# Computing the first modulation group tile by tile, and threading the first two pointwise tiles through it

## The chip, the cores and the metric

The kernel runs on one core of a Trainium2 chip. The metric is the time of one execution in microseconds of device time. It is read from three timed runs; beside them stands one profiled execution, whose trace gives all rows below.

## The reference, cut to what matters

The model has two blocks. The change lies at the very start of the first one: two streams of 256 tokens with 1024 features (`ctx` and `x`, here "g = 0 and 1") are normalised, modulated by a vector that depends on the condition `c`, and sent through a pointwise layer with a gate.

```python
sc, scc = silu(c), silu(c_ctx)
mod_l = split(sc @ w_mod[0] + b_mod[0], 6)      # 1024 -> 6 x 1024
mod_c = split(scc @ w_mod[0] + b_mod[0], 6)
hl = rms_norm(xl, norm1_g[0]) * (1 + mod_l[1]) + mod_l[0]
hc = rms_norm(xc, norm1_g[0]) * (1 + mod_c[1]) + mod_c[0]
u = h @ conv_w_pw1                               # 1024 -> 2048
a, gate = split(u, 2)
u = a * sigmoid(gate)                            # then a depthwise convolution ...
```

`mod[0]` is the shift and `mod[1]` the scale: these two, of the first layer, are the "first modulation group". Everything after (the convolution, an MLP, attention, the second block) is not touched.

## The kernel before

**Layout.** Activations lie feature-major: a tile holds 128 features on the partitions and 512 tokens (both streams) in the free dimension; eight such tiles are the 1024 features. `X` is the input, `H` first its squares and then the normalised input, `CH[:, 0]` and `CH[:, 1]` the high and the low part of the modulated input. A pointwise product is made of three fp32r products (high by high, low by high, high by low).

**Weights.** All weights come as panels of 128 x 1024 numbers (512 KB) in one fixed order through a ring of four slots, loaded by the SP queue in order (L489). A panel that TensorE reads as it is ("m" in `FIRST`, the modulation's) gives its slot back when the matmuls have read it (`natives_done`). A panel of a pointwise layer ("s") is split first: ScalarE casts its high part into `WS` (`upper`, L1487), VectorE subtracts to get the low part (`lower`, L2017), and only that gives the slot back (`lowers_ready`). Before load n is issued, SP waits until panel n - 4 has been given back:

```python
if n >= RING:
    native, split = freed(n - RING)
    if native:
        sp.wait_ge(natives_done, native)
    if split:
        sp.wait_ge(lowers_ready, split)
```

**Order of the stream.** Panels are counted from 0 here. Panels 0 to 15 are the first modulation group, 16 to 19 the panels of the first two pointwise output tiles (the two halves that the gate joins) and of the next pair; then modulation panels of the later groups and pointwise panels take turns.

**The first modulation group.** A panel holds 128 rows of `w_mod` and half of the group's 2048 columns. `mod_panel` (L652) multiplies the condition (128 x 32, two columns used) by 512 columns at a time: two matmuls per panel, on two of the four 32-column parts of the array. The sum over the eight row tiles ends only with panel 15. `mod_row` copies the bank to SBUF (L1557), `mod_turned` (L662) turns it so that features lie on partitions, `mod_add` and `gain_shift` (L2137, L1993) add the bias and make the gain.

**The norm.** ScalarE squares `X` (L1454), VectorE adds pairs (L2142), TensorE sums over features (`n0sum`, L679, placed behind panel 5), ScalarE takes the root, VectorE the reciprocal (L1999) and eight products `n0_x` (L2145).

**The first two pointwise tiles.** ScalarE makes the high part of each of the eight input tiles (`pw1_u`, L1573, two instructions per tile), VectorE modulates once more and subtracts (L2155, L2159, `pw1_l`). `first_two` runs all eight input tiles with the high part (L559, L560), and then all eight with the low part (L570). Its last low product frees a `WS` buffer: ScalarE then casts panel 19, VectorE subtracts, SP loads further panels, and the modulation panels of the next group follow.

Each engine runs its instructions in the order of the program; waits are on counting semaphores.

Of the kernel before, what the change touches and what calls it, by code (L numbers as in the profile page):

```python
# [13 lines left out]
P = 128  # L14
# [35 lines left out]
     ("ln_b", KT), ("gqa_q", 1), ("gqa_k", 1), ("norm_g", 128), ("mem_g", KT), ("rw_mu", 14), ("w0", 4), ("a0", 4),  # L50
     ("k_k", 4), ("k_a", 4), ("r_k", 4), ("rw_g", 4), ("rw_b", 4), ("rt_g", 4), ("rt_b", 4), ("dsa_q", 2),
     ("dsa_kv", 1), ("sc_w", 12), ("sc_b", 4)])
CONSTS = [("ident", 128), ("ones", 128), ("eps", 4), ("blk", 128), ("gqa_rot", 128), ("rt_rot", 128), ("gqa_cos", 512),
          ("gqa_sin", 512), ("rt_cos", 256), ("rt_sin", 256), ("rt_decay", 1024), ("rw_mask", 256),
          ("rw_level", 64 * RW_LEVELS), ("eye", 64), ("causal", 384)]
CON_HEAD = 260


def columns(table):
# [10 lines left out]

def first_stream():

    mods, splits = "m" * GROUP_PANELS, "s" * (2 * KT)
    order = mods + splits[:4]
    for n in range(2 * KT - 4):
        order += "m" * (MODS_AT[n + 1] - MODS_AT[n]) + "s"
    return order + "m" * (5 * GROUP_PANELS - MODS_AT[2 * KT - 4]) + "s" * KT
# [11 lines left out]
def constant_arrays():  # L89

    f = np.float32
    p = np.arange(P)
    c = {"ident": np.eye(P, dtype=f), "ones": np.ones((P, P), f)}
    c["blk"] = (p[:, None] // 64 == p[None, :] // 64).astype(f)

    def rotation(half):

        m = np.zeros((P, P), f)
        for i in range(P):
            first = i % (2 * half) < half  # L100
            m[i + half if first else i - half, i] = -1.0 if first else 1.0
        return m

    c["gqa_rot"], c["rt_rot"] = rotation(16), rotation(64)
    pos = np.arange(T)
    inv = (f(10000.0) ** (-np.arange(16, dtype=f) / f(16))).astype(f)
# [12 lines left out]
    rel = pos[None, :] - p[:, None]  # L119
    gammas = [np.log1p(-(2.0 ** (-5.0 - h))) for h in range(4)]  # L120
    c["rt_decay"] = np.concatenate(
        [np.where(rel >= 0, np.exp(np.maximum(rel, 0) * g), 0.0) * 128 ** -0.5 for g in gammas], 1)
    i, j = p[:, None] % RW_C, np.arange(RW_C)[None, :]
    strict, upto = (i < j).astype(f), (i <= j).astype(f)
    c["rw_mask"] = np.concatenate([strict, upto, strict, upto], 1)
    c["eye"] = (i == j).astype(f)
    levels = []
    for n in range(RW_LEVELS):
        w = 1 << n

# [33 lines left out]
def weight_stream(a):  # L164
# [2 lines left out]
    def add(*panels):  # L167
        out.extend(np.asarray(x).reshape(-1, P, D) for x in panels)

    mod = iter(np.concatenate([group_panels(a["w_mod"][0]), group_panels(a["w_mod"][1])]))  # L170
    pw1 = k_panels(a["conv_w_pw1"][0])
    split = iter(np.concatenate([np.stack([pw1[:KT], pw1[KT:]], 1).reshape(-1, P, D), k_panels(a["conv_w_pw2"][0])]))
    for kind in FIRST:
# [110 lines left out]
def build(nc, const, vec, xs, mem, weights, out, plan):  # L284
    with ExitStack() as ctx:
# [40 lines left out]
        def at(key, name):  # L326

            return plan.get((key, name), 1)
# [60 lines left out]
        DWS = chunk[:, 5120:5120 + 2 * TAPS * KT].rearrange("p (a n) -> p a n", a=2)  # L389
        RELU, RELU2 = area(19456, 2, 2 * T), area(20480, 2, 2 * T)  # L390
        MOD_BANK = (6, 5, 6, 0, 6, 0)
        TILE_BANK = (0, 1, 3, 4)
        PW2 = lambda j: ps[:, TILE_BANK[j % 4], :]

# [102 lines left out]
        def _(pe):  # L497
# [144 lines left out]
            def mod_panel(g, q):  # L642

                k, right = q // 2, q % 2
                w = panel()
                if g and q == 0 and MOD_BANK[g] in MOD_BANK[:g]:
                    pe.wait_ge(act_done, at("act", f"mod_row{g - 2}"))
                if (g, q) == (3, 0):
                    pe.wait_ge(dve_done, at("dve", f"glu{KT - 2}"))
                for x in range(2):  # L650
                    rows = slice(32 * (2 * right + x), 32 * (2 * right + x) + 32)
                    ins = pe.matmul(ps[rows, MOD_BANK[g], :], SCP[:, k, :], w[:, x * CHUNK:(x + 1) * CHUNK], start=(k == 0),  # L652
                                    stop=(k == KT - 1), skip_group_check=True)
                used(ins, f"mod{g}")
# [17 lines left out]

            pe.wait_ge(inputs_in[0], 16)
            pe.wait_ge(act_done, at("act", "silu_c"))
            for q in range(6):
                mod_panel(0, q)
            for b in range(4):
                pe.wait_ge(dve_done, at("dve", f"n0_add{b}"))
                ins = pe.matmul(ps[:, 2, :], ones, H[:, 2 * b, :], start=(b == 0), stop=(b == 3))  # L679
            s.step(ins.then_inc(pe_done, 1), "n0sum")  # L680
            for q in range(6, GROUP_PANELS):
                mod_panel(0, q)
            mod_turned(0)

            conv_halves = lambda half, k: CH[:, half, k, :]
            rest = [(g, q) for g in range(1, MOD_GROUPS) for q in range(GROUP_PANELS)]
# [6 lines left out]
            for j in range(KT):  # L693
                if j >= 2:
                    pe.wait_ge(dve_done, at("dve", f"glu{j - 2}"))
                else:
                    pe.wait_ge(act_done, at("act", "n0rms"))
                if j == 0:
                    first_two((ps[:, 0, :], ps[:, 1, :]), (True, True), "pw1", conv_halves)
                    plan["split", "pw1_0_1"] = splits[0]  # L700
                    mod_panels(0, MODS_AT[1])
                    continue
                for q in range(2):
                    split_tile(ps[:, 2 * (j % 2) + q, :], f"pw1_{j}_{q}", True, conv_halves)
                    if (j, q) == (5, 1):
                        mod_turned(1)
                    n = 2 * j + q - 1
                    mod_panels(MODS_AT[n], MODS_AT[n + 1])
# [733 lines left out]
        def _(act):  # L1442
# [109 lines left out]
            def mod_row(g):  # L1552

                act.wait_ge(natives_done, at("native", f"mod{g}"))
                if g >= 2:
                    act.wait_ge(pe_done, at("pe", f"mod_turned{g - 2}"))
                s.step(act.copy(ROWS[:, g % 2, :], ps[:, MOD_BANK[g], :]).then_inc(act_done, 1), f"mod_row{g}")  # L1557

# [3 lines left out]
            act.wait_ge(inputs_in[0], 16)  # L1562
            act.wait_ge(inputs_in[2], 16)
            squares("n0", lambda k: X[:, k, :], lambda k: H[:, k, :], KT)
            rms("n0", 2 * T, D)
            mod_row(0)
            uppers("pw1", 0, 2)
            act.wait_ge(dve_done, at("dve", "n0_gain"))
            for k in range(KT):
                act.wait_ge(dve_done, at("dve", f"n0_x{k}"))  # L1570
                for g in range(2):
                    part = slice(g * T, (g + 1) * T)
                    s.step(act.activation(CH[:, 0, k, part], H[:, k, part], ACT.Identity, bias=MOD[:, k, g:g + 1],  # L1573
                                          scale=GS[:, 0, k, g:g + 1]).then_inc(act_done, 1), f"pw1_u{k}")
# [411 lines left out]
        def _(dve):  # L1986
# [156 lines left out]
            invert("n0", 2 * T)  # L2143
            for k in range(KT):
                s.step(dve.tensor_tensor(H[:, k, :], X[:, k, :], RS[:, 0, :], ALU.mult).then_inc(dve_done, 1), f"n0_x{k}")  # L2145
            mod_add(0)
            dve.wait_ge(dve_done, s.n)
            gain_shift(0, 0, v("norm1", 0, 8), 1)
            plan["dve", "n0_gain"] = s.n
            lowers("pw1", 0, 2)  # L2150
            dve.wait_ge(dve_done, at("dve", "n0_gain"))
            for k in range(KT):
                for g in range(2):
                    part = slice(g * T, (g + 1) * T)
                    s.step(dve.tensor_scalar(CV[:, k, part], H[:, k, part], GS[:, 0, k, g:g + 1], mod(0, 0, k, g), ALU.mult,  # L2155
                                             ALU.add).then_inc(dve_done, 1))
                dve.wait_ge(act_done, at("act", f"pw1_u{k}"))
                dve.wait_ge(dve_done, s.n)
                s.step(dve.tensor_tensor(CH[:, 1, k, :], CV[:, k, :], CH[:, 0, k, :].bitcast(F32), ALU.subtract).then_inc(dve_done, 1),  # L2159
                       f"pw1_l{k}")  # L2160
# [734 lines left out]
```

## Time and profile before

| what | us |
|---|---|
| median of three timed runs | 2346.66 |
| lowest, highest | 2345.87, 2347.04 |
| profiled execution, its time | 2338.7 |
| profiled execution, its span | 2336.9 |

The span runs from the first to the last recorded instruction; the time of that execution is 1.8 us longer. The profiled execution is some 8 us shorter than the median of the timed runs. The share of the granted TensorE clock over the whole span is 0.982.

### The profile page before, as it was taken

To read this page: it belongs to the slowest core of one execution; us is meant where nothing else is said; L and a number is where in the kernel's file an instruction comes from. 1 tells how busy PE (TensorE), PEld (TensorE's weight loads), DVE (VectorE), ACT (ScalarE), POOL (GpSimd) and SP (SyncE) were. 2 spreads that over 40 slices of the span, in tenths; PEclk is the share of its full clock that TensorE was granted. 3 is DMA by queue.
4 is the path that set the end of the run, shared out by engine and by line. 5 is a ranking of instruction groups with operands and counts; after the bars stand their busy time and mean duration, and the time that the engine had idled before them with its cause. 6 is when DMAs were issued, how large, how long until landed. Compare 5 with 4: busy or idle time off the path is not lost.

```text
span 2336.9 us, 39241 instructions
## 1 busy us (share of the span) xinstructions
PE 2207.7 (94%) x15820; PEld 1931.0 (83%) x15820; DVE 1503.0 (64%) x2404; ACT 923.8 (40%) x1438; POOL 42.0 (2%) x37
## 2 busy tenths in 40 slices
PE   6999889999989989999999979999999999899997
PEld 2655668888767789999999878789989999688997
DVE  4789664544456765576677874576686676656666
ACT  3224532222234744444344442343454343344443
POOL 0000000000003000000002000000000000000000
PEclk8999999999999999999999998999999999999999
DMA  7768222222222145545544301345545553133553
GB/s 286 262 255 308 84 72 100 90 92 98 91 81 82 54 154 180 183 169 180 188 163 163 118 29 48 107 171 180 182 152 185 184 172 129 61 135 129 187 179 118
DMA packets 93556, 338.88 MB, mean 145 GB/s; under 512 B 10224, under 2 KB 12400, under 8 KB 93168
## 3 DMA queue, kind: packets, MB, share of 16 engines
q1 hardware_dynamic: 92096, 331.84, 40.8%
q10 hardware_dynamic: 1328, 5.21, 0.6%
q8 instruction: 91, 1.49, 0.3%
q14 instruction: 41, 0.34, 0.0%
HBM read 335.96 MB, written 1.05 MB: 144 GB/s over the span
## 4 chain that ended last, share of the span: by engine, by line
PE 86%; DVE 7%; ACT 3%; DMA 2%; issue 1%; SPq 0%; DVEq 0%; ACTq 0%
PE ps L547 21%; PE ps L549 21%; PE ps L548 21%; PE ps L949 2%; PE ps L652 2%; DMA ring<-weights 2%; PE ps L559 1%; PE ps L1207 1%; PE ps L570 1%; DVE WS L2017 1%; PE ps L560 1%; PE ps L1029 1%; DVE RS L2418 1%; PE ps L722 1%; PE ps L897 1%
## 5 line engine op out<-in xcount | busy, mean ns | idle before, releaser
L2017 DVE TENSOR_TENSOR WS<-ring,WS 128x1024 fp32r<-128x1024 f32 x484 | 594.8, 1232 | 380.4 <-ACT WS L1487 378.8
L1487 ACT CAST WS<-ring 128x1024 fp32r<-128x1024 f32 x484 | 504.1, 1044 | 595.5 <-PE ps L549 490.9
L547 PE MATMUL ps<-HS,WS 128*128 128x256 f32 x1968 | 559.7, 284 | 2.5 <-DVE WS L2017 2.5
L549 PE MATMUL ps<-HS,WS 128*128 128x256 f32 x1968 | 556.8, 283 | 0.0
L548 PE MATMUL ps<-HS,WS 128*128 128x256 f32 x1928 | 545.6, 283 | 0.0
L547 PEld LDWEIGHTS ps<-HS,WS 128*128 128x128 f32 x1968 | 377.6, 192 | 4.8 <-DVE WS L2017 3.8
L549 PEld LDWEIGHTS ps<-HS,WS 128*128 128x128 f32 x1968 | 377.6, 192 | 0.0
L548 PEld LDWEIGHTS ps<-HS,WS 128*128 128x128 f32 x1928 | 370.1, 192 | 1.0 <-issue 1.0
L547 PE MATMUL ps<-HTS,WS 128*128 128x256 f32 x960 | 272.3, 284 | 2.4 <-DVE HTS L2097 1.6
L548 PE MATMUL ps<-HTS,WS 128*128 128x256 f32 x960 | 271.7, 283 | 0.0
L549 PE MATMUL ps<-HTS,WS 128*128 128x256 f32 x960 | 271.6, 283 | 0.0
L547 PEld LDWEIGHTS ps<-HTS,WS 128*128 128x128 f32 x960 | 184.2, 192 | 3.8 <-DVE HTS L2097 2.4
L548 PEld LDWEIGHTS ps<-HTS,WS 128*128 128x128 f32 x960 | 184.3, 192 | 0.0
L549 PEld LDWEIGHTS ps<-HTS,WS 128*128 128x128 f32 x960 | 184.3, 192 | 0.0
L547 PE MATMUL ps<-CH,WS 128*128 128x512 f32 (+1 forms) x464 | 178.6, 385 | 0.4 <-DVE WS L2017 0.4
L549 PE MATMUL ps<-CH,WS 128*128 128x512 f32 (+1 forms) x464 | 176.2, 380 | 0.0
L548 PE MATMUL ps<-CH,WS 128*128 128x512 f32 (+1 forms) x464 | 176.2, 380 | 0.0
L2181 DVE SCALAR_TENSOR_TENSOR arena<-arena,vecs 128x512 f32<-128x512 f32 x191 | 127.8, 744 | 0.0
L547 PEld LDWEIGHTS ps<-CH,WS 128*128 128x128 f32 x464 | 87.2, 188 | 31.0 <-issue 12.2
L1529 ACT ACTIVATE arena<-arena 128x256 f32<-128x256 f32 x88 | 36.8, 418 | 191.6 <-DVE arena L2082 191.6
L548 PE MATMUL ps<-HID,WS 128*128 128x512 f32 (+1 forms) x296 | 112.5, 380 | 0.0
L2126 DVE SCALAR_TENSOR_TENSOR X<-ps,MOD,X 128x256 f32<-128x256 f32 x96 | 42.0, 478 | 100.5 <-PE ps L549 100.5
(415 smaller groups left out, 3113.5 us busy)
## 6 DMA issues: line engine op xcount, KB each, us to landing
ring<-weights SPq DMA_DIRECT2D x630, 512.0 KB, 3.3
X<-xs ACTq DMA_DIRECT2D x1, 2048.0 KB, 8.7
con<-const ACTq DMA_DIRECT2D x1, 2016.0 KB, 9.4
X<-mem ACTq DMA_DIRECT2D x1, 1024.0 KB, 5.6
y<-X SPq DMA_DIRECT2D x4, 256.0 KB, 2.2
vecs<-vec SPq DMA_DIRECT2D x1, 311.5 KB, 7.4
con<-const SPq DMA_DIRECT2D x1, 130.0 KB, 8.5
```

The lines of the kernel that those rows point to most:

```text
L547: pe.matmul(dst, w[0][:, cut], upper, start=first, stop=False, skip_group_check=True)
L548: pe.matmul(dst, w[0][:, cut], lower, start=False, stop=False, skip_group_check=True)
L549: return pe.matmul(dst, w[1][:, cut], upper, start=False, stop=last, skip_group_check=True)
L559: pe.matmul(dst, w[0][:, cut], halves(0, k), start=(start and k == 0), stop=False, skip_group_check=True)
L560: pe.matmul(dst, w[1][:, cut], halves(0, k), start=False, stop=False, skip_group_check=True)
L652: ins = pe.matmul(ps[rows, MOD_BANK[g], :], SCP[:, k, :], w[:, x * CHUNK:(x + 1) * CHUNK], start=(k == 0), stop=(k == KT - 1), skip_group_ ...
L949: ins = pe.matmul(ACC(k), w[:, k * P:(k + 1) * P], src(r), start=(r == 0 and k % 2 == 0), stop=(r == tiles - 1), skip_group_check=True)
L1487: act.copy(WS[:, split % HALVES, 0, :], ring[:, panel % RING, :]).then_inc(uppers_ready, 1)
L1529: s.step(act.activation(HS[:, t % 2, :], SGT[:, t % 2, :], func).then_inc(act_done, 1))
L2017: dve.tensor_tensor(WS[:, split % HALVES, 1, :], ring[:, panel % RING, :], WS[:, split % HALVES, 0, :].bitcast(F32), ALU.subtract).then_in ...
L2126: s.step(dve.scalar_tensor_tensor(out=X[:, k, g * T:(g + 1) * T], in0=src, scalar=gate, in1=X[:, k, g * T:(g + 1) * T], op0=ALU.mult, op1= ...
L2181: ins = dve.scalar_tensor_tensor(out=cv(j), in0=src, scalar=w, in1=cv(j), op0=ALU.mult, op1=ALU.add)
```

## The change

The first group's weights are laid out in another way: one panel now holds the shift columns (or the scale columns) of one feature tile for all eight row tiles. Two panels thus give the complete shift and scale of 128 features, and the group becomes eight separate steps k = 0 to 7, each of two panels.

- `head_mods(k)`: sixteen matmuls of 128 columns (eight per panel) in place of two of 512 per panel. The eight row tiles go to the four 32-column parts of the array, two into each, so the four partial sums lie on four groups of 32 partitions.
- `head_row(k)`: ScalarE copies the 128 x 256 result to SBUF; eight copies in place of one of 128 x 512.
- `head_turned(k)`: two matmuls with a new constant `pick`, which adds the four parts and turns them; sixteen in place of four.
- `head_gain(k)`: VectorE adds the bias and makes the gain of one tile; eight pairs of small instructions in place of one.
- The panels of the first pointwise pair move forward in the stream: from 16 and 17 to places 6 and 7. Their `uppers` still follow the root on ScalarE, their `lowers` follow the eight `n0_x` on VectorE, now ahead of the gains.
- TensorE does `head_mods` 0 to 2, `n0sum`, `head_mods` 3 and 4, and then one loop over the eight input tiles: turn tile k, (after k = 1, 3 and 6) one more `head_mods`, the high products of tile k - 1, the low products of tile k - 2.

The core of the diff:

```diff
-    mods, splits = "m" * GROUP_PANELS, "s" * (2 * KT)
-    order = mods + splits[:4]
+    order = "m" * 6 + "ss" + "m" * (GROUP_PANELS - 6) + "ss"
...
+            def head_mods(k):
+                if k >= 2:
+                    pe.wait_ge(act_done, at("act", f"head_row{k - 2}"))
+                for x in range(2):
+                    w = panel()
+                    for half in range(2):
+                        for quarter in range(4):
+                            n, rows = 2 * quarter + half, slice(32 * quarter, 32 * quarter + 32)
+                            ins = pe.matmul(ps[rows, 6 - k % 2, x * P:(x + 1) * P], SCP[:, n, :], w[:, n * P:(n + 1) * P],
+                                            start=(half == 0), stop=(half == 1), skip_group_check=True)
+                    used(ins, f"head{k}")
...
-            for q in range(6, GROUP_PANELS):
-                mod_panel(0, q)
-            mod_turned(0)
+            head_mods(3)
+            head_mods(4)
...
-                    first_two((ps[:, 0, :], ps[:, 1, :]), (True, True), "pw1", conv_halves)
+                    for k in range(KT):
+                        head_turned(k)
+                        if k in (1, 3):
+                            head_mods(5 + k // 2)
+                        if k >= 1:
+                            high(k - 1)
+                        if k >= 2:
+                            low(k - 2)
+                        if k == KT - 2:
+                            head_mods(KT - 1)
+                    high(KT - 1)
+                    low(KT - 2)
+                    low(KT - 1)
...
             for k in range(KT):
-                act.wait_ge(dve_done, at("dve", f"n0_x{k}"))
+                if k in (1, 3):
+                    head_row(5 + k // 2)
+                if k == KT - 1:
+                    head_row(k)
+                act.wait_ge(dve_done, at("dve", f"n0_gain{k}"))
...
-            mod_add(0)
-            dve.wait_ge(dve_done, s.n)
-            gain_shift(0, 0, v("norm1", 0, 8), 1)
-            plan["dve", "n0_gain"] = s.n
             lowers("pw1", 0, 2)
...
+            head_gain(0)
             for k in range(KT):
+                if k + 1 < KT:
+                    head_gain(k + 1)
```

`high(k)` has four matmuls of 512 columns and waits for `pw1_u{k}`, `low(k)` has two and waits for `pw1_l{k}`. The constant table grows by the two columns of `pick`.

## Rows read from the trace of the kernel before

**Rows 1.** Page, part 4: share of the chain by engine.
```profile
PE 86%; DVE 7%; ACT 3%; DMA 2%; issue 1%; SPq 0%; DVEq 0%; ACTq 0%
```

**Rows 2.** Chain of waits, 0 to 160 us: start, us, what.
```profile
25.02 6.35 DMA ring<-weights
...
34.61 5.10 DMA ring<-weights
...
40.68 1.59 ACT CH L1573 x3
...
43.06 0.43 PE ps L560
...
51.32 3.52 PE ps L570 x15
54.92 1.05 ACT WS L1487
56.06 1.24 DVE WS L2017
...
58.27 5.77 DMA ring<-weights
64.08 1.05 PE ps L652 x4
```

**Rows 3.** Timeline, 16 to 31 us: start, us, instruction, idle before.
```profile
16.32 1.05 PE L652 MATMUL ps<-ring,arena 128*32 128x512 f32 x4 [0.42 <-DMA ring<-weights]
...
18.45 1.05 PE L652 MATMUL ps<-ring,arena 128*32 128x512 f32 x4 [1.07 <-DMA ring<-weights]
...
19.43 3.70 PE L679 MATMUL ps<-H,con 128*128 128x512 f32 x8
...
27.28 4.90 DVE L2145 TENSOR_TENSOR H<-X,RS 128x512 f32<-128x512 f32 x8
...
27.57 3.19 PE L652 MATMUL ps<-ring,arena 128*32 128x512 f32 x8 [2.20 <-DMA ring<-weights]
```

**Rows 4.** Timeline of the SP queue, 24 to 42 us.
```profile
24.16 1.75 SPq L489 DMA_DIRECT2D ring<-weights  x4
...
40.13 0.33 SPq L489 DMA_DIRECT2D ring<-weights  x1
```

**Rows 5.** Timeline, 36 to 49 us.
```profile
36.34 0.58 ACT L1557 COPY arena<-ps 128x512 f32<-128x512 f32 x1 [12.48 <-PE ps L652]
...
36.98 1.06 PE L662 MATMUL ps<-con,arena 128*128 128x8 f32 x8 [0.68 <-ACT arena L1557]
...
38.08 0.19 DVE L2137 TENSOR_TENSOR MOD<-ps,vecs 128x32 f32<-128x32 f32 x1 [5.89 <-PE ps L662]
38.30 0.17 DVE L1993 SCALAR_TENSOR_TENSOR GS<-MOD,vecs 128x16 f32<-128x16 f32 x1
38.81 1.23 DVE L2017 TENSOR_TENSOR WS<-ring,WS 128x1024 fp32r<-128x1024 f32 x1 [0.34 <-ACT WS L1487]
...
43.29 0.34 ACTq L1576 DMA_DIRECT2D con<-const  x1
43.40 0.73 DVE L2155 TENSOR_SCALAR arena<-H,GS,MOD 128x256 f32<-128x256 f32 x2
43.65 5.02 ACT L1573 ACTIVATE CH<-H,MOD,GS 128x256 fp32r<-128x256 f32 x10
...
44.24 0.69 DVE L2159 TENSOR_TENSOR CH<-arena,CH 128x512 fp32r<-128x512 f32 x1
```

**Rows 6.** Groups by line and shape, 1366 to 1372 us: busy, mean ns.
```profile
L1197 PE MATMUL ps<-arena 64*64 64x128 f32 x128 | 3.7, 271 | 0.7 <-ACT arena L1809 0.7
```

**Rows 7.** Timeline, 54.9 to 56 us.
```profile
54.99 0.16 PEld L652 LDWEIGHTS ps<-ring,arena 128*32 128x32 f32 x8 [0.37 <-issue]
54.99 1.07 PE L652 MATMUL ps<-ring,arena 128*32 128x512 f32 x8
```

**Rows 8.** Busy time by stretch; the last three columns are granted clock, DMA share and GB/s.
```profile
30.00:32.00 2.00, 1.35 (x4) 0.19 (x4) 2.00 (x4) 0.00 (x0) 0.00 (x0) 0.50 0.97 371
...
40.00:42.00 2.00, 0.00 (x0) 0.00 (x0) 1.23 (x3) 2.00 (x4) 0.00 (x0) 0.50 0.95 326
42.00:44.00 2.00, 1.71 (x4) 1.46 (x5) 1.89 (x6) 2.00 (x5) 0.00 (x0) 0.50 0.80 281
44.00:46.00 2.00, 2.00 (x7) 1.59 (x7) 1.79 (x5) 2.00 (x5) 0.00 (x0) 0.69 1.01 338
```

More of the change, by code:

```diff
@@ L52 @@
      ("dsa_kv", 1), ("sc_w", 12), ("sc_b", 4)])
-CONSTS = [("ident", 128), ("ones", 128), ("eps", 4), ("blk", 128), ("gqa_rot", 128), ("rt_rot", 128), ("gqa_cos", 512),
+CONSTS = [("ident", 128), ("ones", 128), ("eps", 4), ("pick", 2), ("blk", 128), ("gqa_rot", 128), ("rt_rot", 128), ("gqa_cos", 512),
           ("gqa_sin", 512), ("rt_cos", 256), ("rt_sin", 256), ("rt_decay", 1024), ("rw_mask", 256),
           ("rw_level", 64 * RW_LEVELS), ("eye", 64), ("causal", 384)]
-CON_HEAD = 260
+CON_HEAD = 262
 def columns(table):
@@ L93, in constant_arrays @@
     c = {"ident": np.eye(P, dtype=f), "ones": np.ones((P, P), f)}
+    c["pick"] = (p[:, None] % 32 == np.arange(2)[None, :]).astype(f)
     c["blk"] = (p[:, None] // 64 == p[None, :] // 64).astype(f)
@@ L168, in add @@
         out.extend(np.asarray(x).reshape(-1, P, D) for x in panels)
-    mod = iter(np.concatenate([group_panels(a["w_mod"][0]), group_panels(a["w_mod"][1])]))
+    head = k_panels(a["w_mod"][0][:, :2 * D])
+    head = np.stack([head[:KT], head[KT:]], 1).reshape(-1, P, D)
+    mod = iter(np.concatenate([head, group_panels(a["w_mod"][0][:, 2 * D:]), group_panels(a["w_mod"][1])]))
     pw1 = k_panels(a["conv_w_pw1"][0])
@@ L391, in build @@
         MOD_BANK = (6, 5, 6, 0, 6, 0)
+        HEAD_ROW = lambda k: area(9728 + 256 * k if k < 4 else 20480 + 256 * (k - 4), 2, P)
         TILE_BANK = (0, 1, 3, 4)
@@ L645, in mod_panel @@
                 w = panel()
-                if g and q == 0 and MOD_BANK[g] in MOD_BANK[:g]:
+                if g >= 4 and q == 0:
                     pe.wait_ge(act_done, at("act", f"mod_row{g - 2}"))
@@ L674, in _, with head_turned @@
             pe.wait_ge(act_done, at("act", "silu_c"))
-            for q in range(6):
-                mod_panel(0, q)
+            def head_mods(k):
[9 more added lines that the diff above has]
+                    used(ins, f"head{k}")
+            def head_turned(k):
+                pe.wait_ge(act_done, at("act", f"head_row{k}"))
+                if k:
+                    pe.wait_ge(dve_done, at("dve", f"head_mod{k - 1}"))
+                for x in range(2):
+                    ins = pe.matmul(ps[:, 7, 4 * k + 2 * x:4 * k + 2 * x + 2], HEAD_ROW(k)[:, x, :], c("pick"), start=True, stop=True,
+                                    skip_group_check=True)
+                s.step(ins.then_inc(pe_done, 1), f"head_turned{k}")
+            for k in range(3):
+                head_mods(k)
             for b in range(4):
@@ L680, in _ @@
             s.step(ins.then_inc(pe_done, 1), "n0sum")
-            for q in range(6, GROUP_PANELS):
-                mod_panel(0, q)
-            mod_turned(0)
+            head_mods(3)
+            head_mods(4)
             conv_halves = lambda half, k: CH[:, half, k, :]
@@ L695, in _, with high, low @@
                     pe.wait_ge(dve_done, at("dve", f"glu{j - 2}"))
-                else:
-                    pe.wait_ge(act_done, at("act", "n0rms"))
                 if j == 0:
-                    first_two((ps[:, 0, :], ps[:, 1, :]), (True, True), "pw1", conv_halves)
+                    ws = split_panel(), split_panel()
+                    def high(k):
+                        pe.wait_ge(act_done, at("act", f"pw1_u{k}"))
+                        for q, w in enumerate(ws):
+                            for half in range(2):
+                                pe.matmul(ps[:, q, :], w[half][:, k * P:(k + 1) * P], CH[:, 0, k, :], start=(k == 0 and half == 0),
+                                          stop=False, skip_group_check=True)
+                    def low(k):
+                        pe.wait_ge(dve_done, at("dve", f"pw1_l{k}"))
+                        for q, w in enumerate(ws):
+                            ins = pe.matmul(ps[:, q, :], w[0][:, k * P:(k + 1) * P], CH[:, 1, k, :], start=False, stop=(k == KT - 1),
+                                            skip_group_check=True)
+                            if k == KT - 1:
+                                ins.then_inc(splits_used, 1)
+                    for k in range(KT):
[11 more added lines that the diff above has]
+                    low(KT - 1)
                     plan["split", "pw1_0_1"] = splits[0]
@@ L1554, in mod_row @@
                 act.wait_ge(natives_done, at("native", f"mod{g}"))
-                if g >= 2:
+                if g >= 3:
                     act.wait_ge(pe_done, at("pe", f"mod_turned{g - 2}"))
@@ L1564, in _, with head_row @@
             squares("n0", lambda k: X[:, k, :], lambda k: H[:, k, :], KT)
+            def head_row(k):
+                act.wait_ge(natives_done, at("native", f"head{k}"))
+                s.step(act.copy(HEAD_ROW(k), ps[:, 6 - k % 2, 0:2 * P].rearrange("p (x c) -> p x c", x=2)).then_inc(act_done, 1), f"head_row{k}")
+            for k in range(3):
+                head_row(k)
             rms("n0", 2 * T, D)
-            mod_row(0)
             uppers("pw1", 0, 2)
-            act.wait_ge(dve_done, at("dve", "n0_gain"))
+            for k in (3, 4):
+                head_row(k)
             for k in range(KT):
-                act.wait_ge(dve_done, at("dve", f"n0_x{k}"))
+                if k in (1, 3):
+                    head_row(5 + k // 2)
+                if k == KT - 1:
+                    head_row(k)
+                act.wait_ge(dve_done, at("dve", f"n0_gain{k}"))
                 for g in range(2):
@@ L2145, in _, with head_gain @@
                 s.step(dve.tensor_tensor(H[:, k, :], X[:, k, :], RS[:, 0, :], ALU.mult).then_inc(dve_done, 1), f"n0_x{k}")
-            mod_add(0)
-            dve.wait_ge(dve_done, s.n)
-            gain_shift(0, 0, v("norm1", 0, 8), 1)
-            plan["dve", "n0_gain"] = s.n
             lowers("pw1", 0, 2)
-            dve.wait_ge(dve_done, at("dve", "n0_gain"))
+            def head_gain(k):
+                dve.wait_ge(pe_done, at("pe", f"head_turned{k}"))
+                both_of = MOD[:, 0:2 * KT, :].rearrange("p (x k) g -> p k x g", x=2)[:, k]
+                bias = v("b_mod", 0, 2 * KT).rearrange("p (x k) -> p k x", x=2)[:, k].unsqueeze(2).to_broadcast([P, 2, 2])
+                turned = ps[:, 7, 4 * k:4 * k + 4].rearrange("p (x g) -> p x g", x=2)
+                s.step(dve.tensor_tensor(both_of, turned, bias, ALU.add).then_inc(dve_done, 1), f"head_mod{k}")
+                dve.wait_ge(dve_done, s.n)
+                s.step(dve.scalar_tensor_tensor(out=GS[:, 0, k, :], in0=MOD[:, KT + k, :], scalar=1.0,
+                                                in1=v("norm1", k).to_broadcast([P, 2]), op0=ALU.add, op1=ALU.mult).then_inc(dve_done, 1),
+                       f"n0_gain{k}")
+            head_gain(0)
             for k in range(KT):
+                if k + 1 < KT:
+                    head_gain(k + 1)
+                dve.wait_ge(dve_done, at("dve", f"n0_gain{k}"))
                 for g in range(2):
```

## Prediction

> **What bounds the kernel now.** I read the page first: the chain that ended last is 86% TensorE [rows 1]. A change to the first 65 us can therefore only move the time by what it moves the moment from which TensorE runs without a break. So I followed the chain through the start [rows 2]. Up to 40 us it is the arrival of panels, with `n0sum` between; then ScalarE's first high part at 40.68; then the 48 products of the first two tiles, which end at 54.92. What follows is a fixed sequence hung on that end: ScalarE casts panel 19 (1.05 us), VectorE subtracts (1.24 us), the ring moves on, panels land, and TensorE starts the next modulation panels at 64.08. From there the chain is TensorE's up to 160 us. Call E the end of the first two tiles: before, E = 54.92, and 64.08 is E + 9.16. As long as this sequence stays, the change is worth what it does to E.
>
> Last I read the timelines for what each step costs [rows 3 to 7] and the granted clock [rows 8].
>
> **The change part by part.**
>
> *Before the norm.* The order up to `n0sum` is the same: six panels, then the sum. TensorE waited 0.42 and 1.07 us for the last two of these [rows 3]. The new steps may be through a panel sooner, give slots back sooner, and win at most these 1.5 us; they may win nothing if the clock, at half for the first panels, rises later. I take 0.75. VectorE's `n0_x` then end at 27.28 + 4.90 - 0.75 = 31.4 (bounds 30.7 to 32.2).
>
> *The ring.* This is what speaks most against the change. The two split panels now sit at places 6 and 7, so loads 10 and 11 wait for their `lowers`, and everything behind them on the SP queue waits too. The `lowers` stand behind the eight `n0_x` on VectorE. At 1.23 us each [rows 5] they end at 32.7 and 33.9. Before, loads 10 to 13 were issued from 24.16 on, and the first was in use at 27.57, 3.4 us later [rows 3, 4]. Now load 10 is usable at about 32.7 + 3.4 = 36.1 and load 11 at 37.3. TensorE has nothing in the 11 us or so between `head_mods(3)` and these: `head_mods(4)` stands in its order ahead of the first turning, so the first turning waits although its own panels came long ago. `head_mods(4)` ends at about 38.4 (bounds 37.7 and 39.5). Before, all sixteen panels were through at 36.3, when `mod_row` began [rows 5].
>
> *What TensorE has to do from 38.4 on,* at the full clock:
> - 48 products of 512 columns. Fifteen took 3.52 us [rows 2], so 0.235 each: 11.3 us, as before.
> - Sixteen turning matmuls in place of four. Four appear as 8 records in 1.06 us [rows 5]; less a tail of some 0.2 for the last, 0.11 us each (my estimate). Sixteen are 32 records: 3.4 us. Before, turning cost 1.06 us, outside this stretch; now it lies between the products.
> - Six panels of `head_mods` 5 to 7. The nearest row for small matmuls in separate parts of the array with 128 columns is L1197: 128 records in 3.7 us, 0.029 us each [rows 6]. A panel has eight matmuls, 16 records: 0.47 us, and with some tail 0.55. The nearest row for the same 32-wide weights is two panels in 1.0 us [rows 7], 0.5 each, which says the same. Six: 3.3 us.
>
> Together 18.0 us.
>
> *Waits that the loop adds.* Turning 1 waits for the bias of tile 0 (0.4 us, the two small VectorE instructions of [rows 5]). At the end `head_row(7)` must copy before turning 7 (about 0.5 us); then VectorE has gain 7, and twice 0.73 + 0.69 us for tiles 6 and 7 [rows 5], 3.2 us in all with its gaps near 3.9, while TensorE has 2.8 us of products: 1.1 us more. Waits: 2.0 us. In the middle VectorE needs 0.73 + 0.69 + 0.4 = 1.8 us a tile, TensorE 0.43 + 0.94 + 0.47 = 1.84, ScalarE 1.0 [rows 5] plus a copy now and then, so nobody else sets the pace. The eight gains, in place of one, are hidden only by TensorE being as slow; without that cover they would cost 0.4 us a tile.
>
> *The clock.* Before, it was at half at 40 to 44 us, while TensorE stood still and then began the products, and came back within 44 to 46 us [rows 8]; a product took 0.43 us at the lower level, 1.2 GHz [rows 2]. It had also stayed at half at 30 to 32 us, where TensorE was busy 1.35 of 2 us on modulation panels [rows 8]. Now TensorE stands still for 11 us ahead of the loop, and the loop begins with short matmuls that leave gaps. I take the clock as coming back at the same moment, about 45.2 us. Work done in the 6.8 us up to then counts half, less the waits in them: 3.0 us lost. Bounds: 0, if the early panels count, and 6, if the turnings keep it low for two times as long.
>
> *Sum.* E = 38.4 + 18.0 + 2.0 + 3.0 = 61.4, which is 6.5 us later than 54.92. Bounds: 37.7 + 18.0 + 1.1 + 0 = 56.8 (+1.9) and 39.5 + 18.0 + 2.0 + 6.0 = 65.5 (+10.6).
>
> *Behind E.* The sequence to the restart hangs on the cast of panel 19, which still waits for the last low product, so it stays at 9.2 us. One transfer moves: ScalarE issues the rest of the constants (2 MB) at 43.29 [rows 5], running ahead of ten activations. Now those activations each wait for a gain, so the issue moves to the last gain, about 57 us, and its 2 MB share the DMA with panels 22 to 25. Bounds 0 and 1 us, since most of it is through by then; I take 0. Freed cover on the other side: the copies on ScalarE and the two columns of the constants cost nothing, since ScalarE idled 12.48 us ahead of `mod_row` [rows 5].
>
> The profiled execution, 2338.7 us with 2336.9 of span and 1.8 around it, would become 2345.2. The median of the runs shown is 8.0 above it; the same 6.5 us there give 2353.2.
>
> **A rule weighed.** The row L652 shows eight weight loads of the 32-wide kind begun together and taking 0.16 us in total beside 1.07 us of matmul [rows 7], so half of them ran under matmuls in flight. The Trainium skill, "TensorE: Matmul & The Clock Gate", section "The mechanism", says that a weight load overlaps matmuls in flight only where its row group differs; here all use all 128 rows. By that rule the sixteen loads of a panel would stand in the open and the change would cost 14 to 17 us (the first rival below); by the row it costs 6.5. The trace disagrees for this form, and its row is what the sum uses.
>
> **The rivals.**
> - *Loads in the open.* If the weight loads of `head_mods` don't overlap, a panel takes 16 times some 0.11 us, the spacing of the turning's records, whose weights are 128 wide [rows 5], 1.8 us in place of 0.55. Six panels add 7.5 us, and those before `n0sum` up to 3 more: E + 14 to + 17, 2361 to 2364. For it: sixteen loads a panel where four were. Against it: [rows 6, 7]. Chance 0.09.
> - *A quick clock.* The short matmuls of `head_mods` 4 and 5 wake the clock at 39 to 40 us, and the start wins its 1.5 us. Then E is 57 to 59.5, +2 to +4.5: 2348.7 to 2351.2, within what can be told from no change. Against it: the stretch at 30 us [rows 8]. Chance 0.27.
> - *The other side: the ring isn't held.* If panels 6 and 7 were given back before load 10 is due at about 24 us, `head_mods(4)` would end near 28, and the loop could begin when the first `n0_x` is there: 28.5 + 18.0 + 2.0 + some 1.5 of clock = 50, or -5: 2341.7. It is decided by whether the `lowers` run before 28 us. The order on VectorE, `n0_x` and then `lowers`, speaks against it. Chance 0.06.
> - *Nothing arrives.* Should E move but the restart be set by DMA that does not depend on it, the time stays at 2346.7. Against it: SP issued load 20 at 40.13, as the first `lower` ended [rows 4, 5], so the loads follow the splits. Chance 0.05.
>
> **How the numbers follow.** The forecast, a loop that is TensorE's and begins late, has 0.53, with a range of its own of +4.5 to +10.6. About 0.2% (4.7 us) is what a measurement of this kernel can tell from no change. Slower: the forecast nearly whole and the open loads, 0.62. Same: the quick clock, nothing arriving, and a little: 0.31. Faster: 0.07. The range takes the bounds of the sum, +1.8 to +10.9 with some contention: 2348.5 to 2357.6; outside lie the ring not held, nothing arriving, and the open loads, 0.2.
>
> **What would show it.** In the new trace: a wait of TensorE for DMA of some 11 us that ends at 36 us, SP issuing load 10 at once behind the first `lower` near 32.7; `head_mods` of two panels in 1.1 us at the full clock; turnings of 0.43 us between the products; the last low product near 61, and the next modulation panels 9 us behind it. It would be wrong if load 10 is issued before 28 us, if the products are through by 55, or if the restart is not 9 us behind them.

## The result: slower, and by twice what was forecast

| | median us | lowest, highest | runs |
|---|---|---|---|
| before | 2345.87 | 2344.04, 2347.04 | 5 |
| after | 2359.18 | 2354.33, 2361.41 | 5 |

The ratio is 1.0056, with a 95% interval of 1.0044 to 1.0068: 13.3 us slower. The forecast was 6.5 us slower, and its range, 2348.5 to 2357.6, lies 2.6 to 11.7 us above the 2345.87 measured beside it. The direction was right, the size was not. The profiled execution of after, the fastest of its five, has a span of 2352.5 us, 15.6 more than that of before, which also lies below its median.

**The profile after.** First the chain of waits, 0 to 160 us, as [rows 2] were for before (L2211 is `n0_x`, L687 `head_mods`, L697 the turning, L729 and L736 the high and low products, L655 the old `mod_panel`, L1541 and L2083 the cast and the subtraction of a panel):

```profile
29.79 4.90 DVE H L2211 x8
34.69 2.28 DVE WS L2083 x2
37.04 4.23 DMA ring<-weights
41.31 1.08 PE ps L687 x16
...
64.73 1.05 ACT WS L1541
65.88 1.24 DVE WS L2083
...
69.05 7.04 DMA ring<-weights
76.13 1.05 PE ps L655 x4
...
113.32 6.82 DMA ring<-weights
```

The first two tiles end (E) at 64.73, where ScalarE's cast begins; before it was 54.92. The restart, the third modulation panel of the next group, comes at 76.13 in place of 64.08: 12.1 us later. It is 11.4 us behind E, where it had been 9.2. At 113 us the chain shows one more wait for a panel, worth half a microsecond: the sum of squares of the layer norm, 16 matmuls that begin at 241.55 in before, begins at 254.13 here, 12.6 us later.

The timeline of the start, as [rows 3] and [rows 5]:

```profile
18.75 1.08 PE L687 MATMUL ps<-ring,arena 128*32 128x128 f32 x16 [0.96 <-DMA ring<-weights]
...
19.77 5.88 PE L705 MATMUL ps<-H,con 128*128 128x512 f32 x8
...
34.61 2.35 DVE L2083 TENSOR_TENSOR WS<-ring,WS 128x1024 fp32r<-128x1024 f32 x2
...
39.37 1.08 PE L687 MATMUL ps<-ring,arena 128*32 128x128 f32 x16 [12.72 <-DMA ring<-weights]
...
41.31 1.08 PE L687 MATMUL ps<-ring,arena 128*32 128x128 f32 x16 [0.85 <-DMA ring<-weights]
```

Two things are to be seen. The sum of squares took 5.88 us, where [rows 3] have 3.70: most of it ran at the lower clock (the last section shows how that is read). And TensorE waits 12.72 us for panel 10. The SP queue shows why:

```profile
35.92 2.40 SPq L492 DMA_DIRECT2D ring<-weights  x4
```

Load 10 was issued at 35.92, as the first of the two subtractions ended; in before it went out at 24.16 [rows 4]. The busy time by stretch has the same from the other side (last three columns: granted clock, DMA share, GB/s):

```profile
26.00:28.00 2.00, 0.66 (x25) 0.39 (x16) 1.60 (x1) 2.00 (x3) 0.00 (x0) 1.00 0.00 0
28.00:30.00 2.00, 0.00 (x0) 0.00 (x0) 1.97 (x2) 0.52 (x2) 0.00 (x0) 1.00 0.00 0
...
46.00:48.00 2.00, 2.00 (x16) 1.33 (x9) 0.51 (x1) 1.36 (x3) 0.00 (x0) 0.50 0.66 215
48.00:50.00 2.00, 2.00 (x12) 1.74 (x11) 1.10 (x5) 0.85 (x2) 0.00 (x0) 0.98 0.88 326
```

The DMA moved nothing in the first two of these stretches, nor in the others from 24 to 36 us. The clock came back at about 48 us, with the loop already some 6 us old. Inside the loop, at the full clock:

```profile
50.06 0.50 PE L697 MATMUL ps<-con,arena 128*128 128x2 f32 x4
...
50.49 0.81 PEld L687 LDWEIGHTS ps<-ring,arena 128*32 128x32 f32 x32
50.49 1.08 PE L687 MATMUL ps<-ring,arena 128*32 128x128 f32 x32
...
51.50 1.20 PE L729 MATMUL ps<-CH,WS 128*128 128x512 f32 x4
...
52.54 0.63 PE L736 MATMUL ps<-CH,WS 128*128 128x512 f32 x2
...
61.24 0.34 ACTq L1642 DMA_DIRECT2D con<-const  x1
```

From start to start, a turning takes 0.43 us, two panels of `head_mods` 1.0 and four high products 1.04. The constants go out at 61.24, behind the last gain.

### The profile page after: what moved, and what is told of

It reads as the page before. It is cut to its first block, busy times and chain, and to the rows that moved or that the text cites. A ratio compares the mean times of both kernels' runs of the same rounds, so it can differ in the third digit from the quotient of the medians.

```text
span 2352.5 us, 39712 instructions
## 1 busy us (share of the span) xinstructions
PE 2215.6 (94%) x16036; PEld 1946.0 (83%) x16036; DVE 1505.0 (64%) x2418; ACT 926.5 (39%) x1445; POOL 38.7 (2%) x37
## 4 chain that ended last, share of the span: by engine, by line
PE 86%; DVE 8%; ACT 3%; DMA 2%; issue 1%; SPq 0%; DVEq 0%; ACTq 0%
PE ps L550 21%; PE ps L551 21%; PE ps L552 21%; PE ps L1003 2%; PE ps L655 2%; DMA ring<-weights 2%; PE ps L1261 1%; DVE WS L2083 1%; PE ps L562 1%; PE ps L573 1%; PE ps L563 1%; PE ps L776 1%; PE ps L951 1%; PE ps L1083 1%; DVE RS L2496 1%
## 5 line engine op out<-in xcount | busy, mean ns | idle before, releaser
L2083 DVE TENSOR_TENSOR WS<-ring,WS 128x1024 fp32r<-128x1024 f32 x484 | 594.9, 1232 | 383.6 <-ACT WS L1541 382.7
L1541 ACT CAST WS<-ring 128x1024 fp32r<-128x1024 f32 x484 | 504.1, 1044 | 595.0 <-PE ps L552 497.9
L550 PEld LDWEIGHTS ps<-CH,WS 128*128 128x128 f32 x464 | 87.2, 188 | 31.1 <-issue 11.4
## 6 DMA issues: line engine op xcount, KB each, us to landing
con<-const ACTq DMA_DIRECT2D x1, 2016.0 KB, 10.2
```

Of the source, the lines that this page charges most:

```text
L550: pe.matmul(dst, w[0][:, cut], upper, start=first, stop=False, skip_group_check=True)
L1541: act.copy(WS[:, split % HALVES, 0, :], ring[:, panel % RING, :]).then_inc(uppers_ready, 1)
L2083: dve.tensor_tensor(WS[:, split % HALVES, 1, :], ring[:, panel % RING, :], WS[:, split % HALVES, 0, :].bitcast(F32), ALU.subtract).then_in ...
```

## The experiments

In the table, "squares" is the duration of the sum of squares, E and the restart are read as above, and the ratios are to the kernel before, each to its own runs of it on the same chip.

| version | squares | E | restart | ratio, 95% interval |
|---|---|---|---|---|
| before | 3.70 | 54.92 | 64.08 | 1 |
| after | 5.88 | 64.73 | 76.13 | 1.0056, 1.0044 to 1.0068 |
| b1: before, pair moved, ring held | 3.70 | 68.42 | 77.97 | 1.0060, 1.0042 to 1.0079 |
| b2: before, pair moved, ring free | 3.70 | 56.27 | 65.78 | 1.0007, 0.9998 to 1.0016 |
| e1: after, ring free | 4.73 | 54.50 | 65.04 | 1.0020, 1.0007 to 1.0033 |
| e2: after, constants early | 4.87 | 66.40 | 75.76 | 1.0055, 1.0038 to 1.0071 |
| e3: after, early clock | 3.70 | 61.20 | 72.05 | 1.0046, 1.0028 to 1.0064 |
| b3: before, early clock | 3.70 | 54.68 | 63.17 | 0.9997, 0.9987 to 1.0008 |
| e4: after, all three | 3.70 | 54.87 | 63.95 | 0.9991, 0.9981 to 1.0000 |
| e6: e4, VectorE tile by tile | 5.40 | 53.31 | 62.45 | 0.9985, 0.9974 to 0.9996 |
| e8: e6, constants at 40 us | 3.70 | 51.97 | 61.24 | 0.9984, 0.9976 to 0.9993 |
| e9: e8 without the early clock | 3.70 | 53.50 | 63.16 | 0.9992, 0.9983 to 1.0001 |

Runs of one kernel differ by up to 13 us, on the whole the more the lower their granted clock (before: 2337.0 us at 0.985, 2346.4 at 0.979). E and the restart, too, come out of one execution each: e8 and e9, whose squares took the same 3.70 us, differ by 1.5 us in E. So the restart says where time went, and the ratio says how much.

**b1, the pair moved and nothing else.** The kernel before, with its own layout and its own `first_two`.

```diff
-    order = mods + splits[:4]
+    order = mods[:6] + splits[:2] + mods[6:] + splits[2:4]
...
-            mod_row(0)
             uppers("pw1", 0, 2)
+            mod_row(0)
...
+            lowers("pw1", 0, 2)
             mod_add(0)
             dve.wait_ge(dve_done, s.n)
             gain_shift(0, 0, v("norm1", 0, 8), 1)
             plan["dve", "n0_gain"] = s.n
-            lowers("pw1", 0, 2)
```

> The kernel before, with the two split panels moved to places 6 and 7 of the stream alone, and their casts and subtractions placed as in the changed kernel (behind the root, behind the eight products). Layout and loop are those of before. Theory (the held ring): loads 10 to 15 come some 9 us later, the first group ends near 45 in place of 38, the first two tiles near 60 in place of 54.9: 4 to 6 us slower than the kernel before. Rival (the pair was what the first two tiles waited for, so bringing it forward wins what the later loads lose): within 1 us of the kernel before.

E at 68.42, 13.5 us later than before, and 1.0060. From its timeline of TensorE:

```profile
37.30 1.92 PE L652 MATMUL ps<-ring,arena 128*32 128x512 f32 x4 [11.58 <-DMA ring<-weights]
```

The wait for panel 10 is there with the old layout too, 11.58 us of it. The theory held, with a cost more than twice what was expected: the whole group then ends at 51.3 us, and the products begin at the lower clock. Moving the panels, by itself, is as slow as the whole change.

**b2, the same with the ring free.** In b1, `uppers` moves ahead of the root on ScalarE, and `lowers` ahead of the reciprocal on VectorE.

> The kernel before with the two split panels moved to places 6 and 7, and their casts and subtractions moved ahead of the root and the reciprocal, so that the ring is not held. Layout and loop of before. Theory (the held ring is the whole cost of moving the panels): the 12 to 14 us that the held version lost are gone; the eighteen panels take as long as before, so the first two tiles end within 1.5 us of before, and the time is within 0.1% of the kernel before. Rival (moving the panels costs by itself): 4 us or more slower than the kernel before.

```profile
21.85 1.23 DVE L2017 TENSOR_TENSOR WS<-ring,WS 128x1024 fp32r<-128x1024 f32 x1 [5.72 <-ACT WS L1487]
23.25 1.22 DVE L2017 TENSOR_TENSOR WS<-ring,WS 128x1024 fp32r<-128x1024 f32 x1 [0.17 <-ACT WS L1487]
```

Both slots are given back by 24.5 us, E is 56.27, the ratio 1.0007. That is 12 us of E back for the place of two casts and two subtractions. So the theory holds: it is not the place in the stream that costs, it is how long a panel sits in its slot.

**e1, the ring free in the changed kernel.**

```diff
             for k in range(3):
                 head_row(k)
-            rms("n0", 2 * T, D)
             uppers("pw1", 0, 2)
+            rms("n0", 2 * T, D)
...
+            lowers("pw1", 0, 2)
             invert("n0", 2 * T)
             for k in range(KT):
                 s.step(dve.tensor_tensor(H[:, k, :], X[:, k, :], RS[:, 0, :], ALU.mult).then_inc(dve_done, 1), f"n0_x{k}")
-            lowers("pw1", 0, 2)
```

> The changed kernel, with one order turned round: ScalarE casts the first two split panels before it takes the root of the norm, and VectorE subtracts them before the reciprocal and the eight products, so that the two ring slots come free near 26 us and not near 36. Theory (the held ring): load 10 is issued some 9 us sooner, TensorE's wait of 12.7 us goes, the loop over the input tiles then starts when VectorE's products are done, near 35.5, and ends near 57 in place of 64.7: 6 to 8 us faster than the changed kernel, some 5 us slower than the kernel before. Rival (TensorE's extra work in the loop is the whole cost): the end moves by less than 2 us.

```profile
27.35 0.64 PE L687 MATMUL ps<-ring,arena 128*32 128x128 f32 x16 [2.53 <-DMA ring<-weights]
...
32.78 0.15 DVE L2220 TENSOR_TENSOR MOD<-ps,vecs 128x4 f32<-128x4 f32 x1
```

Panel 10 is in use at 27.35 and E is 54.50: 10.2 us of it are back, more than expected (1.15 of them because the squares took 4.73 us in this execution and 5.88 in that of after). The ratio falls from 1.0056 to 1.0020. What starts the loop now is VectorE: its first gain, from 32.78, stands behind the eight `n0_x`. The rival falls.

**e2, the constants issued early.** The `dma_start` of the constants moves from behind `upper("pw1", 2)` to behind `rms("n0", ...)`.

> The changed kernel, with one transfer moved: the 2 MB of constants are issued right behind the root of the norm (about 26 us, where the DMA stands still) and not behind the last gain (61 us). Theory (the constants share the DMA with panels 22 to 25): the restart comes 9.2 us behind the end of the first two tiles and not 11.4, 2.2 us faster than the changed kernel. Rival (those panels are late for another reason): no change, within 0.5 us.

```profile
66.40 1.05 ACT WS L1541
...
69.74 5.97 DMA ring<-weights
75.76 1.05 PE ps L655 x4
```

The restart is 9.4 us behind E, and not 11.4: the term is as expected. The time is not: 1.0055. E itself came 1.7 us later, in a run whose clock was back only at about 53 us. So the profile shows the term, the timed runs don't resolve it.

**e3, an early clock.** Five matmuls of zeros into a bank not yet used, ahead of the first panel.

```diff
+            pe.wait_ge(pool_done, at("pool", "pad"))
+            for _ in range(5):
+                pe.matmul(ps[:, 3, :], arena[:, 0:P], arena[:, 0:512], start=True, stop=True)
             pe.wait_ge(inputs_in[0], 16)
             pe.wait_ge(act_done, at("act", "silu_c"))
```

> The changed kernel, with five matmuls of zeros on TensorE ahead of the first panel (from about 5 us, into a bank not yet in use). Theory (the short matmuls leave the clock at half up to 24.5 us, which makes the sum of squares 5.9 us and not 3.7): the granted clock is full by 12 us, the sum takes 3.7 us, and everything up to the end of the first two tiles comes 2 to 3 us sooner; 2 to 3 us faster than the changed kernel. Rival (the clock at the start doesn't matter, or zeros don't raise it): no change, within 0.5 us.

```profile
17.72 0.64 PE L690 MATMUL ps<-ring,arena 128*32 128x128 f32 x16 [0.63 <-DMA ring<-weights]
18.29 3.70 PE L708 MATMUL ps<-H,con 128*128 128x512 f32 x8
```

A panel takes 0.64 us and not 1.08, the squares 3.70, and E is 61.20, 3.5 us earlier, 2.2 of them by the squares. The ratio went from 1.0056 to 1.0046; the intervals overlap, so of the whole time this is a likely gain and not a shown one.

**b3, the same matmuls in the kernel before.** A control.

> The kernel before with the five matmuls of zeros alone, as a control. Theory (only the short matmuls left the clock at half at the start; before, it rose at 14.5 us by itself, and the first panels wait for DMA): no change, within 0.1%. Rival (an early clock is worth something to any version): 2 us or more faster than the kernel before.

0.9997: no change, as the theory had it. Its squares take 3.70, with and without.

**e4, all three remedies.** e1, e3, and the constants behind the copies of tiles 3 and 4.

> The changed kernel with all three remedies: early casts and subtractions of the split pair, the constants issued behind the copies of tiles 3 and 4 (about 30 us), five matmuls of zeros ahead of the first panel. Theory (held ring, clock at the start, shared DMA are separate and add up): the sum of squares takes 3.7 us, the loop starts near 31.5, the first two tiles end near 52, the restart is 9.5 us behind: 2 to 4 us ahead of the kernel before at that point, 0.1% faster or so. Rival (the loop's extra work takes back whatever comes earlier): level with the early-split version, 2 to 4 us slower than the kernel before.

0.9991, just at the edge of faster. E is 54.87 and not 52, so half of the theory failed. From its chain of waits:

```profile
34.24 2.00 PE ps L732 x4
...
36.88 1.91 PE ps L732 x4
...
40.30 1.41 PE ps L690 x32
41.71 1.13 PE ps L732 x4
```

The loop began when it was expected to (its second turning at 31.38), but up to about 41 us it ran at the lower clock: four high products took 2.00 us, and 1.13 afterwards. From 32.3 to 49.8 us TensorE did not wait for any DMA, although the constants were issued at 28.95: panels 14 and 15, the 32 records at 40.30, were read as soon as their turn came.

**e6, VectorE tile by tile.** In e4, `n0_x` of a tile moves into VectorE's loop, ahead of the tile's gain.

```diff
-            for k in range(KT):
+
+            def normed_tile(k):
                 s.step(dve.tensor_tensor(H[:, k, :], X[:, k, :], RS[:, 0, :], ALU.mult).then_inc(dve_done, 1), f"n0_x{k}")
...
+            normed_tile(0)
             head_gain(0)
             for k in range(KT):
                 if k + 1 < KT:
+                    normed_tile(k + 1)
                     head_gain(k + 1)
```

> The version with the three remedies, and VectorE makes the normalised tiles one at a time inside its loop (one product, one gain, two modulations, one subtraction per tile) and not all eight ahead of the first gain. Theory (after the ring is free, the eight products ahead of the first gain set the start of the loop): the first high part comes near 28.5, the first two tiles end near 49 to 50, 2 to 3 us ahead of the version with the three remedies. Rival (VectorE, now with 2.4 us a tile, becomes the pace): the end is where it was or later.

```profile
28.10 11.00 DMA ring<-weights
```

```profile
37.25 0.65 PE L690 MATMUL ps<-ring,arena 128*32 128x128 f32 x16
39.14 0.64 PE L690 MATMUL ps<-ring,arena 128*32 128x128 f32 x16 [1.25 <-DMA ring<-weights]
```

0.9985, E at 53.31: better by 1.6 us in E, but short of 49 to 50. The first row, from the chain of waits, is the whole way of panel 15 from issue to landing, 11 us with the constants on the same DMA. It is not a wait of that length: by the timeline (the other two rows) TensorE worked under it and stood still for 1.25 us. The clock was at half here too, from about 30 to 36 us.

**e8, the constants where the DMA has room.** In e6 they move once more, behind the high part of tile 4.

```diff
-            act.dma_start(con[:, CON_HEAD:CON_N], const[:, CON_HEAD:CON_N]).then_inc(inputs_in[4], 16)
             for k in range(KT):
...
+                if k == 4:
+                    act.dma_start(con[:, CON_HEAD:CON_N], const[:, CON_HEAD:CON_N]).then_inc(inputs_in[4], 16)
```

> The per-tile version (early split pair, zeros ahead of the first panel, VectorE tile by tile), with the 2 MB of constants issued behind the high part of tile 4 and not at 30 us, where they held up panels 14 to 17. Theory (DMA contention was what opened a hole of 4 to 5 us in the loop): the high part of tile 3 comes near 37.5 and not 40 us, the first two tiles end near 49.5 to 50.5, the restart stays 9 to 10 us behind, 3 to 4 us ahead of the kernel before at that point; 0.1 to 0.3% faster than the kernel before. Rival (the loop is paced by VectorE or TensorE, the hole hid nothing): the end stays near 53.

Its chain of waits:

```profile
31.31 2.01 PE ps L732 x4
...
33.96 1.91 PE ps L732 x4
...
38.42 1.13 PE ps L732 x4
...
40.76 0.66 DVE arena L2240 x2
...
43.11 1.10 ACT CH L1642 x2
...
51.97 1.05 ACT WS L1544
```

And from its timeline:

```profile
44.25 1.20 PE L732 MATMUL ps<-CH,WS 128*128 128x512 f32 x4 [0.22 <-ACT CH L1642]
```

The row of 11 us is gone. The ratio is 0.9984, the lowest of all, though its interval overlaps with that of e6; the restart, at 61.24, is 2.8 us ahead of before. E is 51.97, 1.3 us earlier than in e6 and not 3 to 4. Even these 1.3 us are not shown to come from the constants: the squares took 1.7 us less in this execution than in that of e6, and e9, with the constants at the same place, has E at 53.50. There was no hole of 4 to 5 us to close. What is left is in the rows: at 31 and 34 us four products still take 2 us (the lower clock; 1.13 us at 38), and from 40 to 44 us the chain runs over VectorE's work and then ScalarE, though TensorE waits only 0.22 us there. So VectorE is as slow as TensorE in that part, and the rival holds in the main.

**e9, the same without the zeros.**

```diff
-            pe.wait_ge(pool_done, at("pool", "pad"))
-            for _ in range(5):
-                pe.matmul(ps[:, 3, :], arena[:, 0:P], arena[:, 0:512], start=True, stop=True)
```

> The same version without the five matmuls of zeros. Theory (the clock at the start is a cost of its own): the sum of squares takes 5 to 6 us, everything up to the end of the first two tiles is 1.5 to 3 us later than with them, and the time is level with the kernel before or up to 0.15% faster. Rival (what follows hides it, since the loop waits for panels): within 0.7 us of the version with them.

```profile
18.68 0.65 PE L687 MATMUL ps<-ring,arena 128*32 128x128 f32 x16 [1.24 <-DMA ring<-weights]
19.25 3.70 PE L705 MATMUL ps<-H,con 128*128 128x512 f32 x8
```

0.9992, E 1.5 us later than in e8. But the squares took 3.70 us, not 5 to 6: in this execution the clock was up by then without any zeros. The intervals of e8 and e9 overlap. So what the zeros are worth in the whole time stays open.

## Why the prediction went wrong

The mechanism was right: load 10 held back until the subtractions behind the eight `n0_x`, TensorE without work for some 12 us, a loop that is TensorE's and begins late, a restart that follows E. Two terms were mis-sized, one ahead of the loop and one behind it, and the others nearly hit.

- **"They win at most these 1.5 us; they may win nothing if the clock … rises later. I take 0.75."** This step failed first. `n0_x` ends at 34.69 in place of 31.4, 3.3 us late: 2.2 for the squares at the lower clock (5.88 against 3.70), 0.75 for the gain that was not there, 0.5 for a first panel that came that much later in this execution, less 0.2 of other small differences. The late clock was named, but priced as no gain; it had no bound on the side of a loss. With the clock up (e3) the squares took 3.70 and E came 3.5 us earlier. The 2.2 us belong to this execution: with the same TensorE code up to the squares, e1, e2 and e9 took 4.73, 4.87 and 3.70, so what the term is in the median of the timed runs stays open.
- **"The ring."** Right. Load 10 is issued as the first subtraction ends and its panel is in use 3.45 us later (39.37 - 35.92; 3.4 was taken). The second held panel comes 1.94 us behind the first and not 1.2: 0.7 more. So `head_mods(4)` ends at 42.3 and not 38.4.
- **"What TensorE has to do", "waits that the loop adds", "the clock".** Together 23.0 us were forecast, and 64.73 - 42.3 = 22.4 came. A turning takes 0.43 us as forecast, two panels 1.0 (1.1), four products 1.04 (0.94). The clock came back at about 48 us, not at 45.2, but counted from the start of the loop that is 6 us against 6.8.
- **"Behind E … Bounds 0 and 1 us … I take 0."** This step failed too: 11.4 us in place of 9.2. The constants go out at 61.24, not at 57, because E is later, and their 2 MB take the DMA from just the panels that the restart waits for. Issued early (e2), the same stretch takes 9.4 us. The prediction itself named a restart that is not 9 us behind as a sign of being wrong.
- **The sum.** 6.5 forecast, + 3.3 before the norm, + 0.7 panel 11, - 0.6 in the loop, + 2.2 behind E, + 0.5 at the wait of 113 us, is 12.6: the shift read at the layer norm's sum of squares. The medians differ by 13.3. That the two are close does not show that the sum is complete: the five timed runs of after have granted clocks of 0.974 to 0.980 over the whole span (2361.41 us at 0.974, 2354.33 at 0.980), and the 73 runs of before beside the other versions 0.978 to 0.985. How much of the 13.3 us is that, and whether the change lowers the clock, no run separates.
- **The rest of the span**, 3.0 us in the profiled executions (15.6 - 12.6), is no part of it. It lies in stretches where one execution has a granted clock below full and another has not, as here (the column behind POOL), first after, then b3, whose code at this place and before it is that of before but for the five zeros:

```profile
620.00:660.00 40.00, 37.36 (x155) 29.77 (x154) 17.13 (x24) 8.77 (x11) 0.00 (x0) 0.96 0.27 88
```

```profile
620.00:660.00 40.00, 37.36 (x154) 29.75 (x153) 16.36 (x24) 9.90 (x13) 0.00 (x0) 0.96 0.28 92
```

Before and e9 have 1.00 there. The same four versions divide the same way at 740 to 780 us (0.96 against 1.00) and at 1215 to 1245 us (0.94 against 1.00), so it doesn't go with the new layout. Of the other eight versions all have 0.96 in the first two stretches: the profiled executions of before and e9 are the exceptions, 7.2 and 4.6 us faster than the medians of their kernels. The span of b3 is 6.9 us longer than that of before although its ratio is 0.9997, so a difference of a few microseconds between two spans says nothing of the change.

**What the change is made of.** Four versions take it apart by E: with the old layout 68.42 when the ring is held (b1) and 56.27 when it is free (b2); with the new layout and the products threaded between the turnings 64.73 (after) and 54.50 (e1). The held ring costs 12.2 and 10.2 us, the new layout wins 3.7 and 1.8, the earlier place of the two panels costs 1.4 by itself, no more than e8 and e9 differ by. Of this the timed runs show the ring alone: 1.0060 against 1.0007, 1.0056 against 1.0020. What the layout wins is read from one profile each, in which after and e1 lost 2.2 and 1.0 us to late squares, and the ratios (b1 against after, b2 against e1) don't resolve it. Why e1 is still 0.2% slower than before, with E 0.4 us earlier and a restart 1.0 us later, is explained only in part: its timed runs have a mean granted clock of 0.980, and those of before beside it 0.982.

**The rivals.** *Loads in the open*: refuted; the 32 records of two panels took 1.08 us, 0.034 us each, with weights of all 128 rows, in place of the 3.6 us of that rival, and their loads were busy for 0.81 of the same 1.08 us. ([rows 7] give no start of a single load, so that half of them ran under matmuls could not be read there.) The Trainium skill, "TensorE: Matmul & The Clock Gate", section "The mechanism", ties the overlap to a different row group; this trace shows these loads hidden without one. *A quick clock*: no, it was back at about 48 us. *The ring isn't held*: not in this kernel; but where it is made so (e1), E is 54.50 and not the 50 of that rival. VectorE's order then holds the first gain back, but with that mended E is still 53.50 (e9), or 51.97 (e8, with the zeros too), ahead of both kernels; the lower clock, up to 37 or 38 us in all three, takes part of the rest. *Nothing arrives*: no; in every version the restart follows E, by 8.5 to 11.4 us.

## What to carry to other kernels

A panel that is brought forward in a ring with loads in order is paid for by how long it sits in its slot, not by where it stands in the stream: move the work that gives the slot back along with it. A DMA that hangs in an engine's order behind new waits moves with them, so ask which transfers are in flight where it lands, and whether anybody waits for those. And where a step's price hangs on the clock, give it a bound on the side of a loss too.

## What the runs showed that was not expected

Behind the short matmuls of the new layout the squares took from 3.70 us (e9) to 5.88 (after), with 4.73 and 4.87 in e1 and e2: whether the clock is up by then differs from execution to execution. Behind the 512-column matmuls of the old layout they took 3.70 in all four versions. Five matmuls of zeros ahead gave 3.70 in e3, e4 and e8, but 5.40 in e6, so they don't ensure it.

The granted clock reads 1.00 in the first stretches of after although the engine runs at half, and no column says so. It has to be read from spacing, here from the weight loads of the squares in the timeline, one for each 512 columns:

```profile
22.49 0.34 PEld L705 LDWEIGHTS ps<-H,con 128*128 128x128 f32 x1 [0.52 <-issue]
23.34 0.34 PEld L705 LDWEIGHTS ps<-H,con 128*128 128x128 f32 x1 [0.52 <-issue]
24.20 0.19 PEld L705 LDWEIGHTS ps<-H,con 128*128 128x128 f32 x1 [0.52 <-issue]
24.62 0.19 PEld L705 LDWEIGHTS ps<-H,con 128*128 128x128 f32 x1 [0.24 <-issue]
```

Up to 24.2 us they begin 0.85 us apart, and then 0.42: there the clock went from 1.2 to 2.4 GHz. In e2 and e6 the column itself falls to 0.52 and 0.50 at 20 to 22 us, and the squares took 4.87 and 5.40 us.
